# Attention's phases spread over more steps, with four probability buffers instead of three, in a two-layer decoder trunk

## The edit

In stages 2 and 3, `qk` and `qe` come two steps later behind the rotation, and the heads' phases start two steps later (`a`). In all three stages that go through `beside`, a head's `ex` comes one step later, `pt` one, `pc` two and `pv` two, and what follows attention starts two steps later relative to `a`. The probabilities have four buffers in place of three. The list ahead of the first slot (`prelude`) is unchanged but for the buffers.

```diff
         put(k, ("ro", f))
         for n, g in enumerate((4, 0, 1, 2, 3)):
-            put(k + 1 + n, ("qk", f, g))
-            put(k + 2 + n, ("qe", f, g))
-        a = k + 4
+            put(k + 3 + n, ("qk", f, g))
+            put(k + 4 + n, ("qe", f, g))
+        a = k + 6
     for i in range(HEADS):
         b = a + 3 * i // 2
-        for after, name in ((0, "S"), (1, "mx"), (1, "ex"), (3, "pt"), (3, "pc"), (4, "pv")):
+        for after, name in ((0, "S"), (1, "mx"), (2, "ex"), (4, "pt"), (5, "pc"), (6, "pv")):
             put(b + after, (name, f, i))
-    for i, k in ((0, a + 16), (1, a + 28)):
+    for i, k in ((0, a + 18), (1, a + 30)):
         put(k, ("no", f, i), *([("ng", f)] if f == 1 and i else []))
         put(k + 1, ("at", f, i))
         put(k + 1, ("ae", f, i))
-    k = a + 30
+    k = a + 32
     k = chunk(("out", f, 0), k, 1)
...
-        probs = sb("probs", [P, 3, 2 * P])
+        probs = sb("probs", [P, 4, 2 * P])
...
-                    nc.scalar.activation(probs[:, i % 3, 0:nkeys], probs[:, i % 3, 0:nkeys], ACT.Exp,
+                    nc.scalar.activation(probs[:, i % 4, 0:nkeys], probs[:, i % 4, 0:nkeys], ACT.Exp,
...
-                                                  probs[:, j % 3, n * P:(n + 1) * P], ident)
+                                                  probs[:, j % 4, n * P:(n + 1) * P], ident)
...
-                    if j >= 3:
-                        tp.wait_full(dve, ("PT", s, j - 3))
+                    if j >= 4:
+                        tp.wait_full(dve, ("PT", s, j - 4))
                     nc.vector.tensor_tensor_reduce(
-                        out=probs[:, j % 3, 0:nkeys], in0=banks.bank(use)[:, 0:nkeys], in1=mask, scale=-1.0,
+                        out=probs[:, j % 4, 0:nkeys], in0=banks.bank(use)[:, 0:nkeys], in1=mask, scale=-1.0,
```

## What the kernel has to compute

```python
for l in range(DEPTH):                      # DEPTH = 2
    h = rms_norm(x, attn_norm[l])
    x = x + (even_mixer(h, ...) if l % 2 == 0 else odd_mixer(h, ...))   # 16 heads of 64
    h = rms_norm(x, ffn_norm[l])
    x = x + peer_ffn(h, ...)

def peer_ffn(h, w_query, sub_keys, expert_down, expert_up):
    q = (ht @ w_query).reshape(T, PEER_HEADS, 2, PEER_QUERY_DIM // 2)   # 8 heads
    s = jnp.einsum('thpd,hpnd->thpn', q, sub_keys)
    ...                                     # top 16 of 128x128 pairs of keys, g = softmax
    u = expert_down[ic]                     # 128 experts for each token
    a = jax.nn.gelu(jnp.einsum('cd,chkd->chk', xc, u), approximate=False)
    return jnp.einsum('chk,chkd->cd', gc * a, expert_up[ic])
```

## Baseline

| | before |
|---|---|
| time, median of 3 runs | 1533.36 us (1532.04 to 1533.81) |
| profiled execution: time / span | 1533.1 us / 1531.3 us |
| busy: TensorE, VectorE, ScalarE, GpSimd | 86%, 67%, 32%, 37% |
| mean HBM rate over the span | 397 GB/s |
| mean granted TensorE clock | 0.965 |
| gathers: count, moved, share of 16 DMA engines | 512, 536.90 MB, 85.4% |
| chain that ended last | PE 48%, DMA 37%, DVE 9% |

### Its profile

How to read it: one execution, slowest core, us unless ns; L and a number is a source line. 1 busy time by engine, 2 the same in 40 slices (tenths; PEclk the granted TensorE clock), 3 DMA queues, 4 the chain that set the end, 5 groups by cost and what they waited for, 6 DMA issues and landing times.

```text
span 1531.3 us, 12320 instructions
## 1 busy us (share of the span) xinstructions
PE 1324.2 (86%) x3470; PEld 600.1 (39%) x3470; DVE 1024.8 (67%) x2703; ACT 490.6 (32%) x1185; POOL 571.3 (37%) x516
## 2 busy tenths in 40 slices
PE   7998988998997897899897788899998878777877
PEld 3554433553442333444343343354343323222323
DVE  3238687785557866888537777888547777777454
ACT  2524334651222323562222234563222222222112
POOL 0004432344344432344344444444335445444441
PEclk9999998999899998999999999999999999999999
DMA  9809999999999999999999999999999999999996
GB/s 373 332 1 397 420 419 420 361 418 419 417 419 420 420 398 419 408 419 420 415 421 419 421 415 419 380 389 406 419 420 419 420 420 421 419 420 419 420 420 270
DMA packets 83891, 607.63 MB, mean 397 GB/s; under 512 B 9712, under 2 KB 10096, under 8 KB 11888
## 3 DMA queue, kind: packets, MB, share of 16 engines
q0 software_dynamic: 73728, 536.90, 85.4%
q1 hardware_dynamic: 9376, 69.66, 11.3%
q10 hardware_dynamic: 720, 0.29, 0.1%
HBM read 605.77 MB, written 1.05 MB: 396 GB/s over the span
## 4 chain that ended last, share of the span: by engine, by line
PE 48%; DMA 37%; DVE 9%; issue 3%; ACT 3%; POOL 1%; SPq 0%; DVEq 0%; ACTq 0%; POOLq 0%
DMA rows<-experts,ids 36%; PE even L987 18%; PE odd L987 12%; PE mm L858 11%; DVE rows L1316 4%; PE mm L917 1%; DMA rows<-w_in 1%; ACT diags L812 1%; PE odd L858 1%; PE tp L906 1%; PE odd L936 1%; PE tp L969 1%; PE tp L925 1%; POOL rows L663 1%; PE tp L917 0%
## 5 line engine op out<-in xcount | busy, mean ns | idle before, releaser
L663 POOL DMA_INDIRECT rows<-experts,ids x512 | 571.1, 1115 | 935.8 <-PE even L987 419.8
L1316 DVE SCALAR_TENSOR_TENSOR rows<-rows,h_ffn 128x1024 f32<-128x1024 f32 x512 | 626.8, 1226 | 370.5 <-DMA rows<-experts,ids 366.5
L987 PE MATMUL odd<-rows,diags 128*128 128x512 f32 x1024 | 497.5, 626 | 104.0 <-ACT diags L812 103.8
L987 PE MATMUL even<-rows,diags 128*128 128x512 f32 x1024 | 497.8, 617 | 53.7 <-ACT diags L812 53.6
L987 PEld LDWEIGHTS odd<-rows,diags 128*128 128x128 f32 x1024 | 193.3, 197 | 370.6 <-issue 199.2
L987 PEld LDWEIGHTS even<-rows,diags 128*128 128x128 f32 x1024 | 191.7, 195 | 295.2 <-issue 207.1
L812 ACT ACTIVATE diags<-cst,w_now 128x128 f32<-128x128 f32 x512 | 183.5, 391 | 224.4 <-DVE w_now L1310 224.4
L805 ACT ACTIVATE gelus<-dots 128x4 f32<-128x4 f32 (+2 forms) x133 | 27.3, 205 | 526.5 <-DVE rows L1316 526.3
L858 PE MATMUL mm<-weights,act_t 128*128 128x512 f32 x176 | 91.0, 603 | 0.3 <-DVE act_t L1176 0.3
L805 ACT ACT_TABLE_LOAD x56 | 71.8, 1283 | 1.0
L858 PE MATMUL mm<-rows,act_t 128*128 128x512 f32 (+2 forms) x144 | 60.0, 566 | 10.0 <-DMA rows<-w_in 10.0
(11 more groups left out here) (182 smaller groups left out, 932.7 us busy)
## 6 DMA issues: line engine op xcount, KB each, us to landing
weights<-w_in SPq DMA_DIRECT2D x16, 1024.0 KB, 9.4
weights<-w_query SPq DMA_DIRECT2D x12, 1024.0 KB, 9.4
rows<-w_in SPq DMA_DIRECT2D x5, 2048.0 KB, 22.8
rows<-experts,ids POOLq DMA_INDIRECT x512, 15.3
weights<-w_out SPq DMA_DIRECT2D x8, 1024.0 KB, 9.6
rows<-w_out SPq DMA_DIRECT2D x2, 2048.0 KB, 33.4
rows<-w_query SPq DMA_DIRECT2D x2, 2048.0 KB, 31.8
weights<-w_in SPq DMA_DIRECT2D x1, 2048.0 KB, 31.3
```

The source lines that it names most:

```text
L663: pool.indirect_dma_start(out=rows[:, n % RING, :], out_offset=None, in_=experts, in_offset=bass.IndirectOffsetOnAxis(ap=ids[:, n:n + 1], ...
L987: ins = nc.tensor.matmul(pairs[s % 2][c][:, :], diags[:, n % DIAGS, :], rows[:, n % RING, D + CW * c:D + CW * c + CW], start=(j == 0 and s ...
L1316: nc.vector.scalar_tensor_tensor(part, part, 1.0, h_ffn[:, m // SLOTS % 2, :], ALU.mult, ALU.mult, accum_out=dots[:, m % DOTS:m % DOTS + 1 ...
```

## On the chip

New time over old: 0.9974, so close to no change.

| | before | after |
|---|---|---|
| time, median (20 runs each) | 1533.61 us (1531.55 to 1536.67) | 1530.11 us (1528.83 to 1532.59) |
| ratio, after to before | | 0.9974, 95% interval 0.9968 to 0.9980 |
| profiled execution: time / span | 1533.1 / 1531.3 us | 1529.3 / 1527.4 us |
| mean granted TensorE clock | 0.965 | 0.976 |

The medians lie 3.5 us apart. The page of the changed kernel has the same work, but for four more table loads on ScalarE (it loads a table whenever its next function needs another one), and nearly the same busy shares; what moved is the row of transfer rates, in 40 slices of 38.2 us. The eighth slice went from 361 to 405 GB/s, the 26th and 27th from 380 and 389 to 421 and 391, while the 18th fell from 419 to 397.

What follows compares the result with a forecast made beforehand. The prediction took the gathers to bound the slots wherever they run at 420 GB/s, most of the span. Its terms, 3.7 + 1.0 - 0.5 = 4.2 us faster, gave 1529.2 us, range 1525.5 to 1534.0.

Steps and rivals of the forecast that it cites:

- The gathers set the pace: Most of the span: gathers at 420 GB/s bind the slots, so the change pays only where the rate falls.
- The wait for the rotation in stage 3: Stage 3's attention: two slots' sums ahead of the first transposes fill 3.7 of TensorE's 5.60 us wait, coming off the end.
- stage 2's for about 1 us: Stage 2's attention: the same wait, 5.0 us, with little loss behind it, 0.8 us; gain about 1 us.
- The longer steps within attention: Within attention: they remove no work from TensorE, full there already, with no recorded wait for exponentials; given nothing.
- TensorE's long busy stretch behind the wait: Stage 3: TensorE stays full until past 1040 us, so lost time isn't made up; 7.7 us lost in all.
- The fourth buffer: Attention's probabilities: it removes no work from TensorE; given nothing.
- 0.5 us for new waits: Next stage's first selection of experts: output projection and routing come four slots later; 0.5 us taken off the gain.
- The strongest way to the other side: Stages 2 and 3: later routing delays gathers' indices, some 4 us each, about 1537 us; slower by over 0.2%: chance 0.10.

## Looking back

### Why the time came out as forecast, and where the reasons were wrong

The main cause of the measured 3.5 us (1533.6 to 1530.1, ratio 0.9974): at the start of each stage's attention an engine behind VectorE waits some 5 us for it (5.62 us in stage 1, 5.03 in stage 2, 5.60 in stage 3, before). The engines take their phases strictly in the order of the list, and they had too few steps between one another's phases to do other work in that time. With room at every hand-over, TensorE adds more slots' rows ahead of such a wait, the ring's buffers come free sooner, and the gathers stop for less time. In stage 3 GpSimd's longest wait for a free buffer fell from 8.18 to 3.66 us. In stage 1 it stayed at some 7 us (7.02 and 7.24), but a further gather is issued ahead of it, at 255.61 us instead of 262.23. The gain is made in two places. With the longer steps put back in stage 1 alone, the kernel took 1531.9 us, 2.6 us more than the changed kernel with three buffers on the same chip (1529.3 us); what stays, 1.8 us against before by the ratio 0.9988, comes from the later stages. There neither part of the change works alone: stage 3's attention misses 7.6 us of transfers before, 7.8 with the rotation's steps alone, 6.4 with the heads' longer steps alone, and 3.2 with both.

- **The gathers set the pace, and time is lost only where their rate falls under 420 GB/s.** Right. Counting (420 - its GB/s) / 42 us of missed transfers for each stretch of 10 us gives 18.4 us in all before and 13.6 us after, and the profiled spans differ by 3.9 us.
- **The wait for the rotation in stage 3, 5.60 us, would be filled for 3.7 us, and stage 2's for about 1 us, and this comes off the end.** The wait in stage 3 was filled as forecast: 1.9 us of it stayed, 1.42 us for a diagonal that stood behind a waiting GELU in ScalarE's list and 0.49 us for the rotation. But the step from there to the end failed. With this part of the change alone the kernel took 1532.7 us, ratio 1.0002 (0.9992 to 1.0013), and stage 3's attention missed 7.8 us of transfers, against 7.6 before. ScalarE waited 4.85 us for VectorE's first maximum instead, and the next diagonal behind it came late, so TensorE waited 3.66 us one phase further on, and GpSimd 6.20 us for a buffer. Stage 2's 1 us is not to be seen either: its attention missed 1.2 us before and 2.4 us in the changed kernel. Taking away a wait for an engine that is itself late only moves it to the next thing wanted from that engine.
- **The longer steps within attention would bring nothing, as TensorE is full there and its records show no wait for exponentials.** This is the term that failed on the other side. Alone, with the fourth buffer, they gave 1.5 us by the ratio 0.9990 (0.9981 to 0.9999; 2.0 us by the medians), and stage 3's 7.6 us of missed transfers fell to 3.2 only where they stood together with the rotation's steps. Stage 1's dip, 361 GB/s in one slice of the page, is in no term of the forecast; there ScalarE waited 5.62 us in front of the exponential, and TensorE's record names the diagonal (4.53 us), not the exponential.
- **TensorE's long busy stretch behind the wait would hold what it had lost.** Right in part. It was busy for all of 970 to 1050 us; in the changed kernel it is idle for 2.17 us of the ten behind 980, so up to there it was catching up, with four matmuls at little more than half speed first (3.31 us). From 990 to 1050 us it is full in the changed kernel too, at rates of 365 to 414 GB/s, and the 3.2 us that stage 3 still misses are missed there.
- **The fourth buffer gives nothing.** Right: with three buffers the changed kernel took 1529.3 us, ratio 0.9970 (0.9958 to 0.9981).
- **0.5 us for new waits, where the routing comes later.** New dips appear elsewhere: 1.2 us more are missed behind stage 1's attention and 1.2 in stage 2's attention, each less than the 1.6 us by which profiles of equal programs differ. In the latter, the normalisation of eight heads met a sort on VectorE; put one step earlier, that dip went and others came behind it, and the time stayed at 1530.2 us.
- **The strongest way to the other side, the routing meeting the next stage's selection at 4 us in each of two stages.** It didn't happen: from 160 us on GpSimd never waits for indices in the changed kernel, where before there was one such wait, of 1.1 us, at 976 us.

So the forecast sum of 4.2 us and the measured 3.5 us agree by luck, through offsetting errors: the rotation alone was put at 4.7 us and gives nothing that can be measured, the heads' steps were put at nothing and are the half without which the other does not work, and stage 1's 2 to 2.6 us weren't in the sum at all.

That ScalarE can't go past its waiting exponential is what the kernel before shows in stage 1: the exponential ran at 257.23 us, at the end of the wait of 5.62 us, and the diagonal behind it at 257.73 us, though its weights had been written at 247.68 us. The Trainium skill says the same in "TensorE: Matmul & The Clock Gate", section "Architectural detail: the array is 16× 32×32, not 1× 128×128": the queues of ScalarE and VectorE are strict first in, first out. The trace agrees.

What stays open: why the missed transfers come back in part behind stage 1 (0.1 to 0.5 us in three kernels without the heads' steps there or with stage 1 put back, 0.7 to 1.7 us in those that have them and in the one with the exponential moved alone), and how much of the later stages' 1.8 us is stage 2's. Single profiles differ by up to 1.6 us between equal programs, so neither can be read from them. Why VectorE comes late isn't the same everywhere: ahead of stage 3's rotation it was busy for 9.69 of 10 us, while ahead of stage 1's first maximum it was busy for 7.17 and waited for gathered rows itself. No run made VectorE come sooner.

### What to carry to other kernels

In a software pipeline of in-order engines, a late producer is met at each place where something is wanted from it. Before one wait is filled, look for the next phases on every engine that take from the same producer within that time, and give room to all of them in one go; filling the waits of 5 us at one hand-over in two stages, alone, gained nothing here, and together with the next hand-overs it gained about 2 us. And look at every dip in the rate of the resource that binds, also in the stages that the change seems hardly to touch.

### What the runs showed of the hardware

A wait of TensorE can cost more than its length. Four matmuls that take 1.98 us at the full clock took 3.78 us behind an idle stretch of 4.53 us in the kernel before; 3.64 us behind 3.66 us of idle time, with the rotation's steps alone; and 3.48 us behind 2.50 us of it (and four short transposes), in the changed kernel. That is 1.5 to 1.8 us on top of the wait, at the lower of the clock's two levels, 1.2 GHz instead of 2.4, and the clock can stay low for longer than these four: in the first case the granted clock read 0.50 in each microsecond from 258 to 267 us, in the second it was back at 1.00 from 987 us on, where it had left it at 983.

The length of the one wait doesn't decide it. In the changed kernel four matmuls took 1.99 us behind a wait of 2.56 us (at 479.62 us) and behind one of 3.04 us (at 593.15 us), but 3.66 us behind one of 2.36 us (at 260.34 us), which had a wait of 1.97 us close ahead of it. Behind the same wait of 1.24 us in stage 2 they took 1.98 us in the changed kernel and 3.22 us with the rotation's steps alone. What does decide it these rows don't show.

The Trainium skill names two levels for one busy core, 1.2 and 2.4 GHz, and nothing between them, in "TensorE: Matmul & The Clock Gate", section "Part 1: The HAM clock gate (the "warmup" mystery)". The trace agrees: in single microseconds around these waits the granted clock read 0.50 or 1.00, and a value between only where it went from one to the other.
